# Three column blocks of the output projection take their rows of heads 0 to 3 in the softmax items

**Trace summary.** One profiled execution on the slowest core, in us unless ns is written; L12 is line 12 of the kernel. 1 busy time (PEld: TensorE's weight loads), 2 busy tenths in 40 slices (PEclk: granted clock), 3 DMA queues, 4 the chain that ended last, 5 costly groups with the idle time before them and its releaser, 6 DMA issues. The chain is left out here.

```text
span 1120.4 us, 13348 instructions; the slowest of 8 cores (1114.9 to 1120.4 us)
## 1 busy us (share of the span) xinstructions
PE 1023.1 (91%) x5075; PEld 731.4 (65%) x5075; DVE 794.5 (71%) x1205; ACT 638.6 (57%) x993; POOL 18.2 (2%) x23
## 2 busy tenths in 40 slices
PE   5987999999999799999999978999999999989885
PEld 4576877778787688888888644565555555555442
DVE  5568576776755334328455478989999999999775
ACT  6465464655644323225344348887767677687663
POOL 0005000000000000000000000000000000000000
PEclk9987999999999899999999988999999999999999
DMA  8573222233321423225446785999999999999994
GB/s 249 173 180 108 78 77 75 79 110 81 109 75 51 124 99 122 104 75 192 147 150 225 250 276 177 331 341 342 334 338 344 337 332 347 338 331 343 340 340 135
DMA packets 35590, 231.48 MB, mean 207 GB/s; under 512 B 4911, under 2 KB 5167, under 8 KB 8389
## 3 DMA queue, kind: packets, MB, share of 16 engines
q1 hardware_dynamic: 35527, 230.64, 62.3%
HBM read 230.08 MB, written 2.07 MB: 207 GB/s over the span
## 5 line engine op out<-in xcount | busy, mean ns | idle before, releaser
L1753 DVE TENSOR_TENSOR far_lo<-ffn_raw,far_hi 128x1024 fp32r<-128x1024 f32 x290 | 335.1, 1218 | 21.5 <-ACT far_hi L1747 21.4
L1747 ACT ACTIVATE far_hi<-ffn_raw 128x1024 fp32r<-128x1024 f32 x290 | 285.7, 1048 | 34.7 <-DMA ffn_raw<-in_ffn 28.4
L350 PE MATMUL bank<-h_hi,w_hi 128*128 128x512 f32 x512 | 213.4, 417 | 11.3 <-DVE w_lo L540 11.3
L299 DVE TENSOR_TENSOR w_lo<-w_raw,w_hi 128x512 fp32r<-128x512 f32 x237 | 155.2, 699 | 81.7 <-ACT w_hi L293 81.4
L350 PE MATMUL bank<-h_lo,w_hi 128*128 128x512 f32 x512 | 202.0, 394 | 0.0
L350 PE MATMUL bank<-h_hi,w_lo 128*128 128x512 f32 x512 | 201.8, 394 | 0.0
L293 ACT ACTIVATE w_hi<-w_raw 128x512 fp32r<-128x512 f32 x240 | 140.3, 624 | 74.6 <-PE bank L350 69.4
L1683 PE MATMUL bank<-far_hi,h_parts 128*66 128x512 f32 x352 | 138.9, 395 | 0.0
L1684 PE MATMUL bank<-far_hi,h_parts 128*66 128x512 f32 x352 | 138.4, 393 | 0.0
L350 PEld LDWEIGHTS bank<-h_hi,w_hi 128*128 128x128 f32 x512 | 97.8, 191 | 29.4 <-DVE w_lo L540 11.3
L1687 PE MATMUL bank<-far_lo,h_parts 128*66 128x512 f32 x352 | 110.5, 395 | 6.9 <-DVE far_lo L1753 6.9
(11 more groups left out here) (319 smaller groups left out, 1370.2 us busy)
## 6 DMA issues: line engine op xcount, KB each, us to landing
ffn_raw<-in_ffn SPq DMA_DIRECT2D x145, 1024.0 KB, 16.8
w_raw<-in_weights SPq DMA_DIRECT2D x60, 1024.0 KB, 6.1
x_t<-in_x_t SPq DMA_DIRECT2D x3, 1024.0 KB, 14.3
far_once<-in_ffn SPq DMA_DIRECT2D x3, 1024.0 KB, 12.5
w_raw<-in_weights SPq DMA_DIRECT2D x8, 256.0 KB, 13.1
bias_rows<-bias_row SPq DMA_DIRECT2D x10, 149.0 KB
bias_tab<-bias_rows SPq DMA_DIRECT2D x10, 132.0 KB
x_t<-in_x_t SPq DMA_DIRECT2D x2, 512.0 KB, 6.4
```

Source lines behind the costliest of these rows:

```text
L299: nc.vector.tensor_tensor(w_lo[:, q % RING, :], raw_quarter(q), w_hi[:, q % RING, :].bitcast(F32), ALU.subtract).then_inc(lo_done, 1)
L350: m = nc.tensor.matmul(PB[n % 2][:], a[:, s, c], b[:, k, :], start=(k == 0 and i == 0), stop=(k == KT - 1 and i == 2))
L1747: nc.scalar.activation(f_hi[:, q % FRING, :], far_half(q), ACT.Copy).then_inc(far_hi_done, 1)
L1753: nc.vector.tensor_tensor(f_lo[:, q % FRING, :], far_half(q), f_hi[:, q % FRING, :].bitcast(F32), ALU.subtract)\
```

**Old kernel.**

| what | us |
|---|---|
| time, median of two runs (the two runs) | 1156.02 (1123.02 and 1189.03) |
| the profiled execution's own time | 1122.2 |
| span of its slowest core | 1120.4 |
| spans of all cores | 1114.9 to 1120.4 |
| busy PE, DVE, ACT in the span | 1023.1, 794.5, 638.6 |

**Reference program.**

```python
h = rmsnorm(x, norm1_g[l])
proj = jnp.einsum('bsd,dp->bsp', h, w_in[l])
...
mix = jnp.concatenate([o_dn, o_dil, o_nsa], axis=-1).astype(x.dtype)
x = x + jnp.einsum('bsm,md->bsd', mix, w_out[l])
h = rmsnorm(x, norm2_g[l])
u = causal_dwconv(jnp.einsum('bsd,df->bsf', h, ffn_up[l]), ffn_conv[l])
u_gate, u_val = jnp.split(u, 2, axis=-1)
x = x + jnp.einsum('bsf,fd->bsd', jax.nn.silu(u_gate) * u_val, ffn_down[l])
```

**Modification.** Units 0, 1 and 2 are now the rows of heads 0 to 3 for the first three of the four column blocks. They are loaded into places raw0 to raw2 of the ring and multiplied in plain float32, with no high and low parts, one matmul in each softmax item but the first and one after the last. ScalarE copies the three sums to `x1_part`. Their places are loaded again within the same block. In the tail these three column blocks have 3 units instead of 4, and each begins with a product of the identity with its part of `x1_part`. There are now two places used once instead of three. The diff, cut:

```diff
-FAR_ONCE = 3
+FAR_ONCE = 2
...
-BLOCK_UNITS = [KT // 4] * (CB + N_UPB) + [FT // 4] * CB
-N_FFN = sum(BLOCK_UNITS)
+EARLY = 3
+BLOCK_UNITS = [KT // 4 - 1] * EARLY + [KT // 4] * (CB - EARLY + N_UPB) + [FT // 4] * CB
+N_FFN = EARLY + sum(BLOCK_UNITS)
...
-        far_once = [nc.alloc_sbuf_tensor_at("far_once0", [P, UNIT], F32, offset=tab_at)]
-
-        FAR_FIRST = ["once0", "raw0", "raw1", "raw2", "once1", "once2", "raw3"] + [f"h{i}" for i in range(FAR - RAW)]
-        FAR_RING = [p for p in FAR_FIRST if not p.startswith("once")]
+        x1_part = nc.alloc_sbuf_tensor_at("x1_part", [NQ, D_MODEL], F32, offset=tab_at)
+        far_once = []
+
+        FAR_FIRST = [f"raw{i}" for i in range(RAW)] + ["h0", "once0", "once1"] \
+            + [f"h{i}" for i in range(1, FAR - RAW)]
+        FAR_RING = [f"raw{i}" for i in range(RAW)] + [f"h{i}" for i in range(FAR - RAW)]
+        FIRST_ORDER = [FAR_FIRST.index(p) for p in ["raw0", "raw1", "raw2", "once0", "once1", "raw3"] + FAR_RING[RAW:]]
...
+        def wait_far_free(sp, f):
+            before = max(e for e in range(f) if far_place(e) == far_place(f))
+            if before < EARLY:
+                sp.wait_ge(far_used, before + 1)
+            else:
+                sp.wait_ge(far_lo_done, 2 * (before - EARLY + 1))
+
+        def load_first_far(sp):
+            for f in FIRST_ORDER:
                 p = far_place(f)
-                if f >= len(FAR_FIRST):
-                    before = max(e for e in range(f) if far_place(e) == p)
-                    sp.wait_ge(far_lo_done, 2 * (before + 1))
-                elif p == "once0":
-                    sp.wait_ge(att_m, DIL_H)
-                elif p.startswith("once"):
+                if p == "once0":
                     wait_split(sp, ("mlp", 7))
                 elif p.startswith("raw"):
                     wait_raw_free(sp, max(u for u in range(len(STREAM)) if u % RAW == int(p[3:])))
                 elif p == "h0":
                     sp.wait_ge(q_used, 4 * N_SPLIT)
                 sp.dma_start(far_slot(f), t["ffn"][f, :, :]).then_inc(far_in[p][0], 16)
+            far_loaded[0] = len(FAR_FIRST)
...
+        def load_far(sp, last):
+            for f in range(far_loaded[0], last):
+                wait_far_free(sp, f)
+                sp.dma_start(far_slot(f), t["ffn"][f, :, :]).then_inc(far_in[far_place(f)][0], 16)
...
+            PART_BANK = (PQ, X, PQ)
+
+            def part_step(pe, n):
+
+                d, k = divmod(n, 4)
+                if k == 0:
+                    wait_far(pe, d)
+                    if d == 0:
+                        pe.wait_ge(c_m, 1)
+                    elif d == 1:
+                        pe.wait_ge(c_pt, 1)
+                    else:
+                        pe.wait_ge(part_a, 1)
+                m = nc.tensor.matmul(PART_BANK[d][0:NQ, :], mix[:, k, :], far_slot(d)[:, k * QW:(k + 1) * QW],
+                                     start=(k == 0), stop=(k == 3))
+                if k == 3:
+                    m.then_inc(far_used, 1)
+
+            def take_part(act, d):
+                act.wait_ge(far_used, d + 1)
+                nc.scalar.activation(x1_part[:, d * QW:(d + 1) * QW], PART_BANK[d][0:NQ, :], ACT.Copy).then_inc(part_a, 1)
...
-                load_far(sp, len(FAR_FIRST))
+                load_first_far(sp)
+                load_far(sp, len(FAR_FIRST) + EARLY)
...
+                    if i > DIL_H:
+                        part_step(pe, i - DIL_H - 1)
...
+                part_step(pe, 4 * EARLY - 1)
                 trio_values(pe, N_TRIO - 1)
...
+                    if i in (DIL_H + 5, DIL_H + 9):
+                        take_part(act, (i - DIL_H - 5) // 4)
...
-                    .then_inc(near_a, 1)
+                    .then_inc(c_pt, 1)
+                take_part(act, EARLY - 1)
...
+            assert nc.sbuf_base >= tab_at + 4 * D_MODEL
+            sq, taken = sb(c5, "squares", [NQ, QW]), sb(c5, "block_taken", [P, 2, QW])
+            u, tap, gf = sb(c5, "ffn_u", [P, 2, JB, OWN]), sb(c5, "ffn_tap", [P, 2, JB, OWN]), sb(c5, "ffn_gf", [P, JB, OWN])
+            h2_hl, h2f = sb(c5, "h2_parts", [P, 2, KT, NQ], F32R), sb(c5, "h2_block", [P, JB, NQ])
+            assert nc.sbuf_base >= parts_at_byte + 8 * UNIT
             x1 = sb(c5, "x1", [NQ, D_MODEL])
-            h2_hl, h2f = sb(c5, "h2_parts", [P, 2, KT, NQ], F32R), sb(c5, "h2_block", [P, JB, NQ])
-            u, tap, gf = sb(c5, "ffn_u", [P, 2, JB, OWN]), sb(c5, "ffn_tap", [P, 2, JB, OWN]), sb(c5, "ffn_gf", [P, JB, OWN])
-            assert nc.sbuf_base >= parts_at_byte + 8 * UNIT
             f_hi = sb(c5, "far_hi", [P, FRING, FHALF], F32R)
...
+            def work_at(b, at):
+
+                return min(at, 2 * BLOCK_UNITS[b] - 1)
...
-                    ks = (2 * hh, 2 * hh + 1)
+                    k = 2 * hh + (KT - n if b < UP0 else 0)
+                    ks = (k, k + 1)
...
+                        if b < EARLY and hh == 0:
+                            nc.tensor.matmul(acc[0:NQ, :], cst[0:NQ, K_ID, 0:NQ], x1_part[:, b * QW:(b + 1) * QW],
+                                             start=True, stop=False)
+                        if b == 0 and hh == 0:
+                            pe.wait_ge(mix_lo, 1)
...
-                return far_slot(q // 2)[:, q % 2 * FHALF:(q % 2 + 1) * FHALF]
+                return far_slot(EARLY + q // 2)[:, q % 2 * FHALF:(q % 2 + 1) * FHALF]
...
-                        if hh == WORK_ACT and b:
+                        if hh == work_at(b, WORK_ACT) and b:
...
+    out = blocks(w_out)
+    return np.concatenate([w.reshape(-1, P, UNIT) for w in (out[:3, 0], out[:3, 1:], out[3], up, blocks(ffn_down))])
```

More of the change, by code:

```diff
@@ L411, in wait_far @@
             engine.wait_ge(arrived, before + 16 * sum(far_place(e) == far_place(f) for e in range(f + 1)))
-        def load_far(sp, last):
-            for f in range(far_loaded[0], last):
-                p = far_place(f)
-                if f >= len(FAR_FIRST):
-                    before = max(e for e in range(f) if far_place(e) == p)
-                    sp.wait_ge(far_lo_done, 2 * (before + 1))
-                elif p == "once0":
-                    sp.wait_ge(att_m, DIL_H)
-                elif p.startswith("once"):
+        def wait_far_free(sp, f):
[6 more added lines that the diff above has]
+            for f in FIRST_ORDER:
+                p = far_place(f)
+                if p == "once0":
                     wait_split(sp, ("mlp", 7))
@@ L445, in program @@
             far_in.update((f"h{i}", (s, 16)) for i, s in enumerate((*x_in, g1_in, const_in, pad_in)))
-            far_in.update((f"once{i}", (s, 32)) for i, s in enumerate((small_in, bias_in, first_in[0])))
+            far_in.update((f"once{i}", (s, 32)) for i, s in enumerate((small_in, bias_in)))
             far_in.update((f"raw{i}", (s, 16 * (len(range(i, len(STREAM), RAW)) - (i < 2)))) for i, s in enumerate(raw_in))
@@ L1208, in program @@
             cb_hl = nc.alloc_sbuf_tensor_at("cmp_parts", [P, 2, CMP_STRIDE, 2 * NC2], F32R, offset=parts_at_byte)
-            far_once.extend(nc.alloc_sbuf_tensor_at(f"far_once{i}", [P, UNIT], F32, offset=parts_at_byte + 4 * (i - 1) * UNIT)
-                            for i in (1, 2))
+            far_once.extend(nc.alloc_sbuf_tensor_at(f"far_once{i}", [P, UNIT], F32, offset=parts_at_byte + 4 * i * UNIT)
+                            for i in range(FAR_ONCE))
             sb(c3, "parts_arena", [P, (parts_at_byte - nc.sbuf_base) // 4 + 2 * UNIT])
@@ L1228, in program @@
             (par4, pt_zero, vtr_ps, vt_a, att_s, att_e, att_p, att_t, att_pt, att_o, dil_o, cb_v, cb_hi, mid_a, mid_ps, mid_t,
-             cm_ps, cm_v, c_s, c_m, c_e, c_p, c_t, c_pt, c_o, near_a, nsa_o) = sems(
+             cm_ps, cm_v, c_s, c_m, c_e, c_p, c_t, c_pt, c_o, part_a, nsa_o) = sems(
                 "att_", "par_in pt_zero v_turned vt_copied scores exp probs turned pt_copied out dil_taken cmp_blocks cmp_hi "
                 "cmp_mid cmp_mid_turned cmp_mid_copied cmp_ps cmp_taken cmp_scores cmp_max cmp_exp cmp_probs cmp_turned "
-                "cmp_pt cmp_out near nsa_taken")
+                "cmp_pt_and_near cmp_out part_taken nsa_taken")
             VALUES = [n for n in range(2 * DN_H, N_KV) if n % 2 and not KV_CMP <= n < KV_CMP + 4]
@@ L1602, in _ @@
                 dve.wait_ge(c_o, 1)
-                dve.wait_ge(near_a, 1)
+                dve.wait_ge(c_pt, 2)
                 nc.vector.tensor_tensor(mix[:, DN_H + DIL_H:, :], near[:],
@@ L1630, in program @@
             x2 = xr
-            sq, taken = sb(c5, "squares", [NQ, QW]), sb(c5, "block_taken", [P, 2, QW])
             g2, own_ok = sb(c5, "n2_g", [P, KT]), sb(c5, "own_ok", [NQ, 1])
@@ L1642, in units_by @@
             def units_by(b):
-                return FIRST_HALF[b + 1]
+                return EARLY + FIRST_HALF[b + 1]
+            def work_at(b, at):
+                return min(at, 2 * BLOCK_UNITS[b] - 1)
             @block.sync
@@ L1677, in half @@
```

(15 more changed lines are left out.)

**Estimate beforehand.** The prediction took the end to be set by when the DMA's full stretch begins and the units then left. A tail gain of 8 us less 5 us for the items, from 1123.02 us, gave 1119 us, range 1111 to 1127.

**Effect.** Change in run time: -0.8%.

The changed kernel takes 1117.89 us (median of 37 runs) against 1124.92 us (36 runs of the kernel before); the ratio is 0.992, with a 95% interval of 0.9897 to 0.9943. The medians are over all runs and the ratios leave disturbed runs out. Run once more beside the kernel before on one chip it took 1117.66 us against 1123.88 us, ratio 0.9941 (0.9922 to 0.9960). By these two ratios the change gains some 6 to 9 us, 0.6 to 0.8%; the intervals together reach from 4.5 to 11.6 us. The profiled execution took 1116.48 us.

The account below looks back on a forecast made before the run.

Parts of the forecast that it names:

- gain of 8 us in the tail: Tail: 6.2 us from two units more loaded or on their way at its start, plus 2 us from places free sooner.
- 5 us of longer softmax items: Softmax items: about 13 us of new TensorE products, partly fitting 7.3 us of idle time, leave 4 to 6 us on the path.
- landings set the end: Tail: after 1008 us the chain runs through landings; the start of the DMA's full stretch and the units left set the end.
- the engines' work saved in the tail is worth nothing by itself: Tail, three units: what the change takes off VectorE and ScalarE gains 0 us, since the DMA is full in the middle.
- two more units that are loaded ahead of the tail: Before the tail: 14 units loaded first and three refilled make 17 loaded or on their way, two more, worth 6.2 us.
- places that come free sooner: Start of the tail: the ring's first waits are for units that are processed earlier, estimated at 2 us.

**Why the prediction held in its number and missed in its account.**

It forecast 1119 us, 4 us less than the 1123.02 us of one run before, as a gain of 8 us in the tail less 5 us of longer softmax items (which is 3 us, or 1120 us). The time is 1117.89 us against 1124.92 us, and the gain some 6 to 9 us.

- **That landings set the end, and that the engines' work saved in the tail is worth nothing by itself, was half right.** In the changed kernel the chain runs through landings from 1004 us on, and 7.3 us more VectorE work put in from 910 to 925 us left the tail at 439.1 us. But the same work put in at the tail's first halves made it 446.5 us, all 7.4 us by which the change had shortened the tail. Early in the tail VectorE's pace decides when places come free, so there its work is worth its full length.
- **Where the 8 us come from was wrong, though the size was nearly right (the tail got 7.4 us shorter).** The prediction gave 6.2 us to two more units that are loaded ahead of the tail, and 2 us to places that come free sooner. With the refills put off until the tail begins, one unit less than before is loaded ahead of it (16.88 against 17.93 MB), and the kernel still takes 1119.31 us against 1123.88 us; with the refills during the items it takes 1117.66 us on the same chip. So the early loads are worth 1.65 us by these medians (with intervals that overlap), where 6.2 us were forecast, and some 4.6 us remain without them.
- **The main cause of the measured gain** is that three units are already used up when the tail begins. The loads can't run ahead of the free places. Before, once n units of the tail are processed and the places used once are behind, 15 places less those three and n places given back make 12 + n units that could have been loaded; now 14 places, three given back in the items and n - 2 in the tail make 15 + n. That is three units more at the same point of the tail. In the tail's first three stretches of 10 us the DMA share was 0.42, 0.75 and 0.80 before, and 0.87, 0.67 and 0.73 after (means of eight cores), and the queue waited for places alone. By 40 us into the tail 2.19 MB more had been moved, 6.5 us at 339 GB/s; from there the share is 1.00 in both. Of the 2.19 MB, 1.29 were moved ahead of the tail, but they needn't be: with the refills put off, the kernel is 1.05 MB behind the kernel before when the tail begins and 1.69 to 1.81 MB ahead 40 us later, with shares of 0.82, 1.00 and 0.99. The last long landing ends 7.4 us earlier, counted from the start of the tail (422.9 instead of 430.3 us).
- **Three units at 3.08 us would be 9.2 us, and the tail gained 7.4 us.** The tail's own pace got a little worse. On the slowest cores the fourth column block's sum is taken 45.2 us after the start of the tail (721.03 - 675.84) where it was 50.4 us (724.62 - 674.26), 5.2 us sooner, while six halves of a unit less at (713.27 - 701.94) / 8 = 1.42 us, VectorE's pace for the eight halves of a column block before, are 8.5 us. ScalarE's waits for VectorE's product ahead of the second norm grew. In the kernel before, from 674 to 740 us (us in total, times, longest):

```profile
ACT h_parts L1786 <- DVE h_block L1839: 2.0, 4, 0.5
```

  and in the changed kernel:

```profile
ACT h_parts L1837 <- DVE h_block L1890: 9.5, 4, 3.8
```

  The three products with the identity, 1.07 us for the first, are new there too. How the loss divides between these was not measured.
- **The step that failed on the cost side is the 4 to 6 us for the items.** It took the difference of 13 us of new products and 7.3 us of idle time as lying on the path. The products did take 12.3 us, but the items, first scaling to last, took 27.8 us instead of 28.1 us, and the tail starts only 1.0 us later. TensorE had more idle time than what stood in that one group ahead of the transposes, 9.2 us in all from the first scaling to the tail, of which 4.0 us are left (means of eight cores). And its other products got shorter as the clock stayed up: the scores went from 13.1 to 12.2 us, the values from 7.3 to 6.2 us and the transposes from 5.8 to 5.0 us. Idle time (5.2), shorter products (2.8) and delay (1.0) make 9.0 of the 12.3 us; the rest is not accounted for, and part of it is that the records of products overlap (one of 1.02 us starts at 647.50 us, the next at 648.37 us). With nine of the twelve products left out, the items were 28.9 us long and the tail started as late, 33.7 us after the first scaling, so leaving them out gained nothing; but the clock fell with them, from 1.00 to 0.77 between 640 and 655 us, and their cost at an unchanged clock was not measured.
- In the sum only the cost made a difference. The 8 us of the tail came out near the measured 7.4 us though their shares were wrong, which is luck; the cost of 5 us that was 1.0 us made the forecast gain too small by 4 us, and the range of 1111 to 1127 us was wide enough to hold that.

**What to carry to other kernels.**

When a ring of places feeds a stage that the DMA limits, count the places given back by a given time, and not the loads in flight at the stage's start: using a unit up ahead of the stage was worth 7.4 / 3 = 2.5 us here, not quite one load of 3.08 us, and most of that even where the place was filled again only later. Work on the engine that gives back the places cost its full length here where the DMA waited for places (7.4 us of tail for 7.3 us of work), and 0 to 2 us where the DMA was full, so look at the DMA share window by window before pricing it. Time for added products on an engine that waits for others must be read from the whole cycle of the loop and not from one group's idle time.

**What the runs showed of the hardware.**

TensorE's added work kept its clock up and so made its other work faster. Windows of the kernel before, core 6:

```profile
645.00:650.00 5.00, 1.90 (x11) 1.02 (x12) 4.69 (x14) 2.43 (x7) 0.00 (x0) 0.80 0.96 323
650.00:655.00 5.00, 5.00 (x22) 3.76 (x20) 3.28 (x7) 2.79 (x7) 0.00 (x0) 0.52 1.03 351
655.00:660.00 5.00, 4.60 (x20) 1.93 (x18) 3.59 (x8) 1.85 (x5) 0.00 (x0) 1.00 0.98 339
```

Windows of the changed kernel, core 5:

```profile
645.00:650.00 5.00, 3.01 (x10) 1.00 (x10) 4.65 (x16) 2.55 (x7) 0.00 (x0) 1.00 1.01 357
650.00:655.00 5.00, 4.84 (x28) 3.09 (x29) 3.89 (x9) 2.82 (x7) 0.00 (x0) 1.00 0.98 324
```

Before, TensorE was busy 1.90 of 5 us, and the granted clock fell, to 0.80 on the mean of that stretch and 0.52 in the next, nearly all of it at the 1.2 GHz level; TensorE was busy through that next stretch, and the clock was back at 2.4 GHz after it. With the first products in that place it was busy 3.01 us and stayed at 2.4 GHz. With only three of the twelve products the clock from 640 to 655 us was 0.77 again. The Trainium skill, page "TensorE: Matmul & The Clock Gate", section "Part 1: The HAM clock gate", says that the throttled clock is the default and activity releases it; the traces agree, 0.52 after the idler stretch and 1.00 after the busy one.
